# Splitting the scan of the long attention items at column 1024

## The chip, the cores and the metric

The kernel runs on the 8 cores of one Trainium2 chip. Each core works on its own two sequences of the batch of 16, and no core waits for another. The metric is the device time in microseconds of the slowest core.

## The reference

One layer: a layer norm of x, one wide projection into nine parts, stick-breaking attention with a SiLU gate, a 31-tap causal depthwise convolution with its own norm and gate, a gated sum of both branches, an output projection and a last layer norm. What matters here is the attention:

```python
D_MODEL, BATCH, SEQ = 1024, 16, 2048
Q_BLOCK, SB_HEADS, SB_HEAD_DIM = 128, 16, 64

# A[t,s] = sigmoid(l_ts) * prod_{s<j<t} (1 - sigmoid(l_tj)),  l_ts = q_t.k_s / sqrt(64),  s < t
for start in range(0, seq, Q_BLOCK):
    end = start + Q_BLOCK
    logits = jnp.einsum('bqhd,bkhd->bhqk', qf[:, start:end], kf[:, :end])
    mask = s_idx < t_idx
    log_not_beta = jnp.where(mask, jax.nn.log_sigmoid(-logits), 0.0)
    later = lax.cumsum(log_not_beta, axis=3, reverse=True) - log_not_beta
    weights = jnp.where(mask, jnp.exp(jax.nn.log_sigmoid(logits) + later), 0.0)
    outs.append(jnp.einsum('bhqk,bkhd->bqhd', weights, vf[:, :end]))
```

## The kernel before

The sequence is stored reversed, so the product over later keys becomes a running product from the first column on. An **item** is one block of 128 queries of one head against its 128 to 2048 keys. Items come in pairs (two heads, h = 0 and 1, on one pair of PE row groups), 16 pairs to a **channel group** c (two heads), from 2048 keys down to 128, and 8 channel groups to a sequence. So the attention stage is 16 channel groups in all, 512 items, of which the first 16 of each group (256 in all) are longer than 1024 keys: 2048, 1920, 1792, 1664, 1536, 1408, 1280 and 1152, twice each.

An item passes through all engines, each of which runs its own list in order:

- PE writes the logits in pieces of 512 columns (L712, and L718 for the mask) into four PSUM banks, the pieces of both heads in turn: piece 0 of h0, piece 0 of h1, piece 1 of h0, and so on. From the third piece on, a tile of other work (a projection, L620, or a block of the convolution, L690) stands ahead of each piece where one is left (`pair_steps`).
- ACT makes 1 - sigmoid of each piece into `PiX[g % 4]` (L858) and counts `s_sig`. `QK_END[g]` is the count at which item g has all its pieces. Before piece 0 it waits until POOL has finished item g - 4, which used the same buffer.
- DVE runs the product over the whole item in place, `tensor_tensor_scan` (L1042). Its second input is a zero in PSUM (`czero`).
- POOL takes the difference of neighbouring columns into `wb` in bf16 (L568). Among its items it also loads weights (`ws`, L391) and adds up the convolution's sums (L547, L550).
- SP sends `wb` through a DMA transpose into `wT` (L462). In the same queue stand the convolution's transfers, among them the four gathers `R<-u_phases` (L454).
- PE multiplies by the values three pairs later (L734), and DVE gates the result (L1034) ahead of the second item of the pair. DVE also evicts projection tiles between items (L997, L1004).

Around the scan DVE's code is this:

```python
for h in range(2):
    if h == 1:
        ...
    if P < NP:
        g = s * NI + 2 * P + h
        L = item_len(2 * P)
        ib = g % NPIX
        e.wait_ge(s_sig, QK_END[g])
        zb = bass.AP(tensor=czero.tensor, offset=czero.offset, ap=[list(czero.ap[0]), [0, L]])
        e.tensor_tensor_scan(out=PiX[ib][:, 1:L + 1], data0=PiX[ib][:, 1:L + 1], data1=zb, ...)
```

Most tiles live in one large buffer U, so the rows read `U<-U` for logits, scans, differences and transposes alike; the line tells them apart.

Of the kernel before, what the change touches and what calls it, by code (L numbers as in the profile page):

```python
# [9 lines left out]
ALU = mybir.AluOpType  # L10
# [44 lines left out]
def item_len(n):  # L55
    return (NB - ITEMS[n][1]) * 128


def pieces_of(n):
    return (item_len(n) + 511) // 512  # L60
# [101 lines left out]
QK_END = []  # L162
# [4 lines left out]
def build_program():  # L167
# [21 lines left out]
    with ExitStack() as es:  # L189
# [5 lines left out]
        def sem(name):  # L195
            return E(nc.semaphore(name))
# [20 lines left out]
        def uview(off, nelem, dt):  # L217
            if dt == BF16:
                return U[:, off // 2: off // 2 + nelem]
            return U[:, off // 2: off // 2 + 2 * nelem].bitcast(F32)  # L220
# [33 lines left out]
        PiX = [uview(24576 + i * 8208, S + 1, F32) for i in range(NPIX)]  # L254
# [6 lines left out]
        czero = po[1][:, 0:1]  # L261
# [55 lines left out]
        s_cz = sem("s_cz")  # L317
        s_qk = sem("s_qk")
        s_sig = sem("s_sig")
        s_scan = sem("s_scan")  # L320
        s_sub = sem("s_sub")
        s_wT = [sem("s_wT%d" % i) for i in range(NWT)]
# [51 lines left out]
        def barrier(e, k):  # L374
            e.drain().then_inc(s_bar, 1)
            e.wait_ge(s_bar, 5 * k)
# [553 lines left out]
        def dve_prog(e):  # L930
# [4 lines left out]
                            op0=ALU.is_le, op1=ALU.mult).then_inc(s_mask, 1)  # L935
# [14 lines left out]
            for a in range(NPH):  # L950
# [3 lines left out]
            e.tensor_copy(out=cvec[:, :].rearrange("p (i g) -> p i g", i=3),  # L954
                          in_=po[1][:, 0:128].rearrange("p (g i) -> p g i", g=NG)[:, :, 0:3].rearrange("p g i -> p i g"))
            barrier(e, 1)
            for s in range(NSEQ):
                bk = 1 + 6 * s
                e.wait_ge(s_gb, 64 * s + 32)
                for k in range(NB + 5):  # L960
                    if 0 <= k - 1 < NB:
                        g = s * NB + k - 1
# [7 lines left out]
                    if 0 <= k - 3 < NB:  # L970
                        g = s * NB + k - 3
# [6 lines left out]
                    if 0 <= k - 5 < NB:  # L978
                        g = s * NB + k - 5
# [13 lines left out]
                def dve_tile(kind, c, t4, pacc):  # L993
                    key = (s, kind, c, t4)
                    if kind == "z":
                        e.wait_ge(s_evA, EVA[key])
                        e.tensor_tensor(out=szT[c % 2][:, t4 * 512:(t4 + 1) * 512], in0=pacc,  # L997
                                        in1=sg[SGI[key] % 2][:, :], op=ALU.mult).then_inc(s_evD, 1)
                    elif kind == "uv":
                        e.wait_ge(s_acc, ACC[key])  # L1000
                        e.wait_ge(s_evA, EVA[s, "ug", c, t4])
                        if s * NCH + c:
                            e.wait_ge(s_uw, 16 * (s * NCH + c))
                        e.tensor_tensor(out=free_ap(uW, t4 * 128, [[1, 128], [NTAU, NPH]]),  # L1004
                                        in0=pacc.rearrange("p (t a) -> p t a", a=NPH),
                                        in1=sg[SGI[s, "ug", c, t4] % 2][:, :].rearrange("p (t a) -> p t a", a=NPH),
                                        op=ALU.mult).then_inc(s_evD, 1)
# [6 lines left out]
                for P in range(NP + LAG_PV):  # L1014
                    if P < NP:
                        for tile in EARLY[P]:
                            dve_tile(*tile, pj[nt % 2])
                            nt += 1
# [3 lines that stand above are left out]
                                for tile in LATE[P]:  # L1022
                                    dve_tile(*tile, pj[nt % 2])
                                    nt += 1
                            if P >= LAG_PV:
                                p = P - LAG_PV
                                c, qb, hh = ITEMS[2 * p]
                                col0 = qb * 128
                                Q = 4 * c + qb // 4
                                e.wait_ge(s_pv, s * NP + p + 1)  # L1030
                                e.wait_ge(s_evD, EVD[s, "z", c, qb // 4])
                                if Q >= 2 and qb % 4 == 0:
                                    e.wait_ge(s_gw[Q % 2], 256 * s + 16 * (Q // 2))
                                e.tensor_tensor(out=gS[Q % 2][:, (qb % 4) * 128:(qb % 4 + 1) * 128], in0=pv[:, 0:128],  # L1034
                                                in1=szT[c % 2][:, col0:col0 + 128], op=ALU.mult).then_inc(s_gate, 1)
                        if P < NP:
                            g = s * NI + 2 * P + h
                            L = item_len(2 * P)
                            ib = g % NPIX
                            e.wait_ge(s_sig, QK_END[g])  # L1040
                            zb = bass.AP(tensor=czero.tensor, offset=czero.offset, ap=[list(czero.ap[0]), [0, L]])
                            e.tensor_tensor_scan(out=PiX[ib][:, 1:L + 1], data0=PiX[ib][:, 1:L + 1], data1=zb,  # L1042
                                                 initial=1.0, op0=ALU.mult, op1=ALU.max).then_inc(s_scan, 1)
                barrier(e, bk + 3)

                e.memset(bones, 0.0).then_inc(s_bz, 1)
# [72 lines left out]
                for k in range(NB + 7):  # L1119
# [14 lines left out]
                    if 0 <= k - 1 < NB:  # L1134
                        tb = k - 1
                        g = s * NB + tb
# [6 lines left out]
                    if 0 <= k - 3 < NB:  # L1143
                        tb = k - 3
                        g = s * NB + tb
# [13 lines left out]
        block.tensor(pe_prog)  # L1159
        block.scalar(act_prog)  # L1160
        block.vector(dve_prog)
        block.gpsimd(pool_prog)
        block.sync(sp_prog)
# [33 lines left out]
```

## Time and profile before

| | us |
|---|---|
| time, median of 2 runs | 3050.34 (3010.15 and 3090.52) |
| the profiled execution, its own time | 3021.1 |
| its span on the slowest core (core 3) | 3019.5 |
| spans of the 8 cores | 2986.1 to 3019.5 |
| granted TensorE clock, mean of a core | 0.866 to 0.877 |

The profile is of one execution, on the slowest core. The attention stage takes the stretches from about 226 to 1098 us and from about 1720 to 2580 us of the span. The span and the execution's own time differ by 1.6 us.

### The profile page before, as it was taken

What the parts mean: (1) busy time and instruction counts of PE and PEld (TensorE: products, weight loads), DVE (VectorE), ACT (ScalarE), POOL (GpSimd) and SP (SyncE); (2) the same over time, 40 slices, a digit from 0 to 9 for tenths busy, and PEclk for the clock granted to TensorE, in tenths of its full rate; (3) what the DMA queues carried; (4) which work ended last, traced back from release to release, by engine and by line L of the source; (5) the groups of instructions that cost most, each with busy time, mean ns of one, the idle gap of its engine ahead of it and who ended that gap; (6) DMA issues with size and microseconds to landing.
All of it is one profiled execution on the core that took longest, in us unless ns stands there. A gap on an engine that the chain in (4) does not pass through costs nothing.

```text
span 3019.5 us, 49089 instructions; the slowest of 8 cores (2986.1 to 3019.5 us)
## 1 busy us (share of the span) xinstructions
PE 2200.0 (73%) x14792; PEld 1037.7 (34%) x14792; DVE 2130.9 (71%) x1872; ACT 1220.1 (40%) x2221; POOL 1765.2 (58%) x1085
## 2 busy tenths in 40 slices
PE   4477777767776669898606787777777766898873
PEld 3463333323333234343205433333333322343331
DVE  4749888878878753535974298788878887435668
ACT  1415444444544435422333244444444444352322
POOL 1736668667767753345543177677667668233536
PEclk9999888889888779999757888889988887899997
DMA  3467589679769877672143387598589679777322
GB/s 90 97 132 109 109 133 155 110 125 155 119 119 146 139 179 137 118 120 79 56 167 43 45 132 122 120 147 143 109 135 152 113 127 159 178 140 158 38 83 99
DMA packets 841761, 365.14 MB, mean 121 GB/s; under 512 B 764164, under 2 KB 792836, under 8 KB 841510
## 3 DMA queue, kind: packets, MB, share of 16 engines
q1 hardware_dynamic: 654310, 311.66, 48.7%
q0 software_dynamic: 187200, 50.34, 17.3%
q8 instruction: 132, 2.16, 0.3%
q14 instruction: 119, 0.97, 0.1%
HBM read 201.47 MB, written 68.16 MB: 89 GB/s over the span
## 4 chain that ended last, share of the span: by engine, by line
PE 35%; DVE 17%; issue 15%; POOL 12%; DMA 11%; SPq 6%; ACT 2%; POOLq 1%; DVEq 1%; ACTq 0%
PE po L620 11%; PE lg L620 10%; DVE U L1042 7%; POOL U L568 7%; DMA U<-U 6%; SPq L462 4%; PE po L690 3%; PE lg L662 3%; PE lg L712 2%; PE po L734 2%; SPq L454 2%; POOL R L550 2%; DVE R L1004 2%; POOL ws L391 1%; ACT U L858 1%
## 5 line engine op out<-in xcount | busy, mean ns | idle before, releaser
L1042 DVE TENSOR_TENSOR_SCAN U<-U,po 128x1536 f32<-128x1536 f32 (+15 forms) x512 | 1223.9, 2416 | 198.8 <-ACT U L858 198.4
L568 POOL TENSOR_TENSOR U<-U 128x1536 bf16<-128x1536 f32 (+15 forms) x512 | 1016.4, 2000 | 486.3 <-DVE U L1042 370.1
L858 ACT ACTIVATE U<-lg 128x512 f32<-128x512 f32 (+3 forms) x1280 | 611.7, 544 | 716.4 <-POOL U L568 506.2
L620 PE MATMUL po<-hT,ws 128*128 128x512 bf16 x2976 | 752.5, 401 | 28.5 <-DVE R L1004 12.9
L712 PE MATMUL lg<-U 64*128 64x512 bf16 (+3 forms) x1280 | 291.8, 388 | 185.2 <-ACT U L858 180.2
L620 PEld LDWEIGHTS po<-hT,ws 128*128 128x128 bf16 x2976 | 279.3, 102 | 407.9 <-issue 147.9
L734 PE MATMUL po<-U,R 128*64 128x128 bf16 x4352 | 195.8, 241 | 232.0 <-DMA U<-U 149.7
L620 PE MATMUL lg<-hT,ws 128*128 128x512 bf16 x1120 | 262.3, 390 | 38.1 <-DMA ws<-w_in 19.4
L734 PEld LDWEIGHTS po<-U,R 128*64 128x64 bf16 x4352 | 152.9, 121 | 321.4 <-issue 320.2
L391 POOL DMA_DIRECT2D ws<-w_in x144 | 130.1, 906 | 174.1 <-PE lg L620 95.6
L690 PE MATMUL po<-R 128*128 128x512 bf16 x576 | 172.1, 455 | 38.6 <-DMA R<-u_phases 21.8
L712 PEld LDWEIGHTS lg<-U 64*128 64x128 bf16 x1280 | 73.8, 94 | 355.4 <-issue 324.2
L620 PEld LDWEIGHTS lg<-hT,ws 128*128 128x128 bf16 x1120 | 111.7, 100 | 179.5 <-issue 53.9
L1004 DVE TENSOR_TENSOR R<-po,sg 128x512 bf16<-128x512 f32 x64 | 154.3, 2410 | 6.1 <-PE po L620 6.1
L649 PE MATMUL lg<-identb,U 128*128 128x128 bf16 x256 | 32.4, 306 | 160.4 <-POOL U L522 152.6
L522 POOL TENSOR_TENSOR U<-U 128x1024 bf16<-128x1024 f32 x32 | 78.4, 2454 | 117.4 <-DVE U L981 85.1
L779 PE MATMUL lg<-U 128*128 128x512 bf16 x352 | 91.3, 421 | 37.9 <-DVE R L1129 16.7
L690 PEld LDWEIGHTS po<-R 128*128 128x128 bf16 x576 | 60.1, 111 | 136.5 <-issue 98.9
L1034 DVE TENSOR_TENSOR gS<-po,U 128x128 bf16<-128x128 f32 x128 | 38.5, 301 | 90.9 <-PE po L734 90.9
L662 PE MATMUL lg<-ws,hT 128*128 128x128 bf16 x1408 | 86.5, 227 | 16.2 <-DMA ws<-w_in 13.7
L620 PE MATMUL lg<-U,ws 128*128 128x512 bf16 x352 | 88.1, 395 | 11.0 <-DVE U L1109 11.0
L591 POOL TENSOR_TENSOR U<-U 128x1024 f32<-128x1024 f32 x16 | 37.6, 2348 | 95.9 <-DVE U L1101 95.9
(137 smaller groups left out, 2705.0 us busy)
## 6 DMA issues: line engine op xcount, KB each, us to landing
ws<-w_in POOLq DMA_DIRECT2D x144, 256.0 KB, 8.3
U<-x SPq DMA_DIRECT2D x48, 512.0 KB, 4.7
R<-conv_blocks SPq DMA_DIRECT2D x64, 288.0 KB, 3.6
conv_rows<-R SPq DMA_DIRECT2D x64, 256.0 KB, 3.0
U<-conv_rows SPq DMA_DIRECT2D x64, 256.0 KB, 6.0
conv_blocks<-U SPq DMA_DIRECT2D x32, 288.0 KB, 2.9
U<-U SPq DMA_TRANSPOSE x512, 3.7
u_phases<-R SPq DMA_DIRECT2D x16, 512.0 KB, 6.3
```

What stands on the lines that cost most here:

```text
L391: e.dma_start(out=ws3[i % NWS], in_=w_spec(i).rearrange("(k p) n -> p k n", p=128)).then_inc(s_w[i % NWS], 16)
L462: e.dma_start(out=wT[g % NWT][:, 0:nblk * 128].rearrange("p (j q) -> p j q", j=nblk), in_=wb[g % NWB][:, 0:nblk * 128], transpose=True).th ...
L568: e.tensor_tensor(out=wb[g % NWB][:, 0:L], in0=PiX[g % NPIX][:, 0:L], in1=PiX[g % NPIX][:, 1:L + 1], op=ALU.subtract).then_inc(s_sub, 1)
L620: ins = e.matmul(out=acc, lhsT=wt[:, kc, :], rhs=rhs3[:, kc, t4 * 512:(t4 + 1) * 512], start=(kc == 0), stop=(kc == NCH - 1))
L662: ins = e.matmul(out=acc[:, j4 * 128:(j4 + 1) * 128], lhsT=hT3[:, kc, tb_ * 128:(tb_ + 1) * 128], rhs=wt[:, kc, :], start=(kc == 0), stop= ...
L690: ins = e.matmul(out=acc, lhsT=Wc[g % NWC][:, d * 128:(d + 1) * 128], rhs=uP[c % 2][:, t4, d:d + NTAU], start=(d == 0), stop=(d == ND - 1))
L712: ins = e.matmul(out=lq[(nqk + h) % 4][:, 0:mm], lhsT=qT[cb][hs, col0:col0 + 128], rhs=kT[cb][hs, c0:c0 + mm], start=True, stop=(arg > 0))
L734: ins = e.matmul(out=pv[hs, 0:128], lhsT=vrev3[:, qb + j, c * 128 + h * 64: c * 128 + (h + 1) * 64], rhs=wT[(g + h) % NWT][:, j * 128:(j + ...
L779: ins = e.matmul(out=PP[(2 * tb + half) % 6], lhsT=mT3[:, kc, tb * 128:(tb + 1) * 128], rhs=wo[half][:, kc, :], start=(kc == 0), stop=(kc ...
L858: e.activation(out=PiX[g % NPIX][:, 1 + arg * 512: 1 + arg * 512 + m], in_=lq[nqk % 4][:, 0:m], func=AF.Sigmoid, scale=-0.125).then_inc(s_ ...
L1004: e.tensor_tensor(out=free_ap(uW, t4 * 128, [[1, 128], [NTAU, NPH]]), in0=pacc.rearrange("p (t a) -> p t a", a=NPH), in1=sg[SGI[s, "ug", c ...
L1042: e.tensor_tensor_scan(out=PiX[ib][:, 1:L + 1], data0=PiX[ib][:, 1:L + 1], data1=zb, initial=1.0, op0=ALU.mult, op1=ALU.max).then_inc(s_sc ...
```

## The change

An item of more than 1024 keys is scanned by two instructions. The first covers columns 1 to 1024 and waits only for the first two pieces of that item. The second covers the rest, waits for all pieces and, by the new semaphore `s_half`, for the first scan; its start value is read from column 1024, which the first scan wrote (a [128, 1] operand in SBUF, where before it was the constant 1.0). Only the second counts `s_scan`, for which POOL waits. Shorter items run as before. Nothing else is touched.

```diff
+        s_half = sem("s_half")
...
+            nhalf = 0
...
                             ib = g % NPIX
+                            if L > 1024:
+                                e.wait_ge(s_sig, QK_END[g] - 2 * (pieces_of(2 * P) - 2))
+                                zb = bass.AP(tensor=czero.tensor, offset=czero.offset, ap=[list(czero.ap[0]), [0, 1024]])
+                                e.tensor_tensor_scan(out=PiX[ib][:, 1:1025], data0=PiX[ib][:, 1:1025], data1=zb,
+                                                     initial=1.0, op0=ALU.mult, op1=ALU.max).then_inc(s_half, 1)
+                            lo = 1024 if L > 1024 else 0
                             e.wait_ge(s_sig, QK_END[g])
-                            zb = bass.AP(tensor=czero.tensor, offset=czero.offset, ap=[list(czero.ap[0]), [0, L]])
-                            e.tensor_tensor_scan(out=PiX[ib][:, 1:L + 1], data0=PiX[ib][:, 1:L + 1], data1=zb,
-                                                 initial=1.0, op0=ALU.mult, op1=ALU.max).then_inc(s_scan, 1)
+                            if lo:
+                                nhalf += 1
+                                e.wait_ge(s_half, nhalf)
+                            zb = bass.AP(tensor=czero.tensor, offset=czero.offset, ap=[list(czero.ap[0]), [0, L - lo]])
+                            e.tensor_tensor_scan(out=PiX[ib][:, 1 + lo:L + 1], data0=PiX[ib][:, 1 + lo:L + 1], data1=zb,
+                                                 initial=PiX[ib][:, lo:lo + 1] if lo else 1.0,
+                                                 op0=ALU.mult, op1=ALU.max).then_inc(s_scan, 1)
```

DVE's list where one channel group ends and the next begins, before (a scan is listed as SCALAR_TENSOR_TENSOR; the last number is its length):

```order
L1042 SCALAR_TENSOR_TENSOR U<-U,po 128x128 [waits s_sig]
L1042 SCALAR_TENSOR_TENSOR U<-U,po 128x2048 [waits s_sig]
L1034 TENSOR_TENSOR gS<-po,U 128x128 [waits s_pv,s_evD]
L1042 SCALAR_TENSOR_TENSOR U<-U,po 128x2048 [waits s_sig]
L1042 SCALAR_TENSOR_TENSOR U<-U,po 128x1920 [waits s_sig]
```

The same place of DVE's list in the changed kernel, whose scans stand at L1045 (first part) and L1053:

```order
L1053 SCALAR_TENSOR_TENSOR U<-U,po 128x128 [waits s_sig]
L1045 SCALAR_TENSOR_TENSOR U<-U,po 128x1024 [waits s_sig]
L1053 SCALAR_TENSOR_TENSOR U<-U,po 128x1024 [waits s_sig,s_half]
L1036 TENSOR_TENSOR gS<-po,U 128x128 [waits s_pv,s_evD]
L1045 SCALAR_TENSOR_TENSOR U<-U,po 128x1024 [waits s_sig]
L1053 SCALAR_TENSOR_TENSOR U<-U,po 128x1024 [waits s_sig,s_half]
L1045 SCALAR_TENSOR_TENSOR U<-U,po 128x1024 [waits s_sig]
L1053 SCALAR_TENSOR_TENSOR U<-U,po 128x896 [waits s_sig,s_half]
```

Each long scan has become two that stand next to each other; the gate and the evictions keep their places, and the first part of h1 stays behind the second part of h0.

## Rows read from the trace of the kernel before

**Rows 1.** The page: costliest groups; busy us, mean ns, then idle time before and its releaser

```profile
L1042 DVE TENSOR_TENSOR_SCAN U<-U,po 128x1536 f32<-128x1536 f32 (+15 forms) x512 | 1223.9, 2416 | 198.8 <-ACT U L858 198.4
L568 POOL TENSOR_TENSOR U<-U 128x1536 bf16<-128x1536 f32 (+15 forms) x512 | 1016.4, 2000 | 486.3 <-DVE U L1042 370.1
L858 ACT ACTIVATE U<-lg 128x512 f32<-128x512 f32 (+3 forms) x1280 | 611.7, 544 | 716.4 <-POOL U L568 506.2
```

**Rows 2.** Waits over the whole span: us in total, times, longest

```profile
POOL U L568 <- DVE U L1042: 370.1, 133, 13.2
DVE U L1042 <- ACT U L858: 198.4, 70, 12.0
PE po L734 <- DMA U<-U: 149.7, 58, 8.3
```

**Rows 3.** Timeline of DVE, one channel group: start, us, then idle time and releaser

```profile
327.04 0.41 DVE L1042 TENSOR_TENSOR_SCAN U<-U,po 128x128 f32<-128x128 f32 x1
335.99 4.42 DVE L1042 TENSOR_TENSOR_SCAN U<-U,po 128x2048 f32<-128x2048 f32 x1 [8.54 <-ACT U L858]
340.32 0.27 DVE L1034 TENSOR_TENSOR gS<-po,U 128x128 bf16<-128x128 f32 x1
...
357.38 3.89 DVE L1042 TENSOR_TENSOR_SCAN U<-U,po 128x1792 f32<-128x1792 f32 x1 [1.93 <-ACT U L858]
...
377.99 6.32 DVE L1042 TENSOR_TENSOR_SCAN U<-U,po 128x1536 f32<-128x1536 f32 x2
384.23 0.26 DVE L1034 TENSOR_TENSOR R<-po,U 128x128 bf16<-128x128 f32 x1
...
402.06 0.29 DVE L1034 TENSOR_TENSOR gS<-po,U 128x128 bf16<-128x128 f32 x1 [3.48 <-PE po L734]
...
442.07 4.42 DVE L1042 TENSOR_TENSOR_SCAN U<-U,po 128x2048 f32<-128x2048 f32 x1 [8.53 <-ACT U L858]
```

**Rows 4.** Timeline of ACT and PE at the group's start

```profile
327.44 2.07 ACT L858 ACTIVATE U<-lg 128x512 f32<-128x512 f32 x4 [1.33 <-PE lg L718]
327.92 3.59 PE L620 MATMUL po<-hT,ws 128*128 128x512 bf16 x8
335.28 1.09 ACT L858 ACTIVATE U<-lg 128x512 f32<-128x512 f32 x2
```

**Rows 5.** Timeline of POOL, the same group

```profile
340.61 3.60 POOL L568 TENSOR_TENSOR U<-U 128x2048 bf16<-128x2048 f32 x1 [12.32 <-DVE U L1042]
...
346.62 6.94 POOL L568 TENSOR_TENSOR U<-U 128x2048 bf16<-128x2048 f32 x2
355.66 3.39 POOL L568 TENSOR_TENSOR U<-U 128x1920 bf16<-128x1920 f32 x1 [2.10 <-DVE U L1042]
361.47 3.17 POOL L568 TENSOR_TENSOR U<-U 128x1792 bf16<-128x1792 f32 x1 [2.43 <-DVE U L1042]
365.45 3.17 POOL L568 TENSOR_TENSOR U<-U 128x1792 bf16<-128x1792 f32 x1 [0.80 <-DVE U L1042]
...
379.57 7.95 POOL L568 TENSOR_TENSOR U<-U 128x1536 bf16<-128x1536 f32 x3
```

**Rows 6.** Timeline of SP's queue, then PE, the same group

```profile
385.74 3.77 SPq L454 DMA_DIRECT2D R<-u_phases  x4
389.67 7.83 SPq L462 DMA_TRANSPOSE U<-U  x1
400.32 1.49 PE L734 MATMUL po<-U,R 128*64 128x128 bf16 x24 [5.84 <-DMA U<-U]
```

**Rows 7.** Scans by shape, 330 to 450 us: busy, mean ns, idle before

```profile
L1042 DVE TENSOR_TENSOR_SCAN U<-U,po 128x2048 f32<-128x2048 f32 x4 | 17.7, 4416 | 17.1 <-ACT U L858 17.1
L1042 DVE TENSOR_TENSOR_SCAN U<-U,po 128x1024 f32<-128x1024 f32 x2 | 4.5, 2270 | 0.0
```

**Rows 8.** Timeline of DVE in the first norm

```profile
61.86 0.69 DVE L966 BATCH_NORM_STATS2 st<-U 128x6 f32<-128x512 f32 x1
62.47 0.68 DVE L967 BATCH_NORM_STATS2 st<-U 128x6 f32<-128x512 f32 x1
63.25 0.21 DVE L969 BATCH_NORM_AGGREGATE mv<-st 128x2 f32<-128x12 f32 x1
```

**Rows 9.** Two small DVE lines: duration ns min/median/max, starts

```profile
L974 DVE RECIPROCAL rstd<-rstd x32: 136/138/151, 56.2 to 1602.7; 128x1 f32<-128x1 f32 x32
L976 DVE SCALAR_TENSOR_TENSOR nmr<-mv,rstd x32: 159/896/901, 56.5 to 1602.9; 128x1 f32<-128x1 f32 x32
```

## The prediction

> **What bounds the kernel now.** I read the page's groups first, then the waits, then one channel group engine by engine. The groups show a ring: POOL's differences wait for DVE's scans (370.1 us), ACT's sigmoids wait for POOL's differences (506.2 us), DVE's scans wait for ACT (198.4 us) [rows 1]. No engine is full, so what counts is who is last at each place of a group. The waits add a fourth member: PE's value products wait 149.7 us for the DMA transposes [rows 2].
>
> The group from 336 to 442 us is typical: from its first scan at 335.99 to the next group's at 442.07 it takes 106.1 us [rows 3]. It has three parts.
>
> First, its start. The last short scan of the group before begins at 327.04, and then DVE is idle for 8.54 us, until the last piece of the first 2048-key item is there [rows 3]. Yet four sigmoids (pieces 0 and 1 of both heads) ran in one row from 327.44 to 329.51, and piece 1 of h0 is the third of them, so it is done near 329.0. Pieces 2 and 3 come late because PE does a tile of 3.59 us ahead of piece 2 and more ahead of piece 3, whose two sigmoids start only at 335.28 [rows 4]. POOL meanwhile waits 12.32 us for the first scan [rows 5].
>
> Second, from 336 to about 366 us DVE hands to POOL: POOL waits 2.10, 2.43 and 0.80 us for scans, and DVE itself waits 1.93 us for ACT ahead of the first 1792-key item [rows 3, 5]. After that POOL runs without a wait.
>
> Third, from about 385 us the queue on SP is last: four gathers (3.77 us), then one transpose that takes 7.83 us to issue, and PE waits 5.84 us for it [rows 6]; DVE waits 3.48 us for PE in turn [rows 3]. The rest of the group has only items that the change leaves alone.
>
> **What a split costs.** A scan of 2048 columns takes 4.416 us and one of 1024 takes 2.270 [rows 7]. Two halves are 4.540, so the fixed part of one more scan is 0.12 us. The second part must wait for the first on its own engine. The trace has such a wait in the norms: two statistics instructions with no wait between them start 0.61 us apart at a length of 0.69; the aggregate, which waits for the second, starts 63.25 - 62.47 = 0.78 us after it at a length of 0.68, so 0.10 after its end. An instruction behind a scan starts 0.09 before the scan's end (340.32 against 335.99 + 4.42) [rows 3, 8]. Between the parts the 0.10 replaces nothing, since the item's own end still overlaps with what follows. So a split costs 0.12 + 0.10 = **0.22 us** of DVE where DVE is busy, 16 times a group and 256 times in all, 56 us of DVE time. It cannot be below 0.12, as each column costs the same in either form.
>
> The Trainium skill, in "VectorE: DVE Perf Modes", section "The DRAIN you can't avoid", says that a semaphore between two Vector instructions costs nothing, as the next waits for the empty pipe anyway. By that the split would cost 0.12 us and the gain below would be about 0.9 us a group more. The statistics rows do not agree: the pitch grows from 0.61 to 0.78 with the wait, so 0.22 stands.
>
> One thing no row shows: a DVE instruction that reads a [128, 1] start value from SBUF. All scans here take a constant. The near rows are two tiny instructions: a reciprocal with one SBUF input takes 0.138 us in the median, and one with two SBUF inputs takes 0.896, at a minimum of 0.159 [rows 9]; it is the second that seems to wait for POOL. I take the scan to be like the first, since its streams stay one in SBUF and one in PSUM. The other end is 0.22 + (0.896 - 0.138) = 0.98 us a split.
>
> **What it brings, step by step through the group.** (1) The first part of the first item runs from 329.0 to 331.3 in the idle time; its cost is covered there. The second part waits until 335.99 as before, but takes 2.27 instead of 4.42: the scan ends 2.15 us earlier, and POOL starts at 338.5 in place of 340.61.
> (2) DVE is back to back for the next three items (2048 h1, 1920 twice): 3 x 0.22 = 0.66 is lost, and 1920 h1 ends 1.5 us earlier. POOL's second difference comes after its two sums, so it keeps the whole 2.15, and with it the sigmoids of the 1792 pair, which wait for it.
> (3) At 357.38 DVE waits 1.93 us for the last piece of 1792 h0. Its first 1024 columns are there by then, so the first part fills that gap. DVE's lead is now 2.15 + 1.93 - 4 x 0.22 = 3.2 us: the scan ends at 358.1, not 361.3. The last piece, 2.15 earlier at about 355.2, is in time for the second part at 356.2.
> (4) POOL follows: its difference of 1792 h0 moves from 361.47 to 358.3, that of h1 from 365.45 to 362.4, 3.0 us earlier. From here POOL is the busy one and DVE's extra cost is covered by POOL's backlog until DVE has lost it again: at 1536 h1, the ninth item behind the first, DVE's lead is 4.08 - 9 x 0.22 = 2.1 us. The scan ended about 381.4 before (377.99 + 3.4), and POOL took it up some 0.9 us later, in the row of three differences that starts at 379.57 [rows 3, 5]. So POOL's lead there is 2.1 + 0.7 = 2.8, and about 2.3 one item later.
> (5) SP's queue acts on the differences of 1536 h0 (3.0 earlier) and h1 (2.8 earlier), so gathers, the long transpose and PE's product at 400.32 move with them, by 2.3 to 3.0. DVE's further six splits (1.3 us) are paid inside the 3.48 us for which it waits there. Past it nothing is longer than before but one split (0.2 us), which the next short wait takes.
>
> So a group gives back 2.3 to 3.0 us; I take 2.7. All 16 groups start in this way: 8.53 us of idle time at 442.07, the same kind of wait in the others. 16 x 2.7 = 43 us, against the profiled execution's own 3021.1: **2978 us**. That execution stands between the two timed runs, 3010 and 3090, near the lower; 2978 is meant for an execution of its kind, 1.4% shorter. Against the median 3050 it would look like 2.4%, which I put down to the higher of the two runs.
>
> **The rivals.** *All of the lead is kept* (chance 0.13). If a split costs 0.12 and ACT's later waits are filled too, a group gives 2.15 + 1.93 = 4.1 us: 16 x 4.1 = 66, so 2955 us. For it: DVE has three such waits in a group. Against: the statistics rows.
>
> *The lead is lost at the transposes* (chance 0.22). If the 7.83 us issue and PE's 5.84 us are set by the transfers as such, and not by when the differences of the 1536 items are there, then starting earlier only lengthens the wait at 400.32. The third part then stays where it is, and what is left is at most some 0.5 us a group: 8 us, so 3013 us. For it: that wait is there in the groups, and it is the longest on PE's side. Against: the queue is fed by POOL shortly before, and was not held up before that.
>
> *The second part waits for POOL* (chance 0.13, the slower one). If the start value in SBUF makes the scan behave as the instruction with two SBUF inputs, a split costs 0.98 us. DVE's lead at 1536 h1 is 4.08 - 9 x 0.98 = -4.7, less 0.7 of slack: POOL is 4.0 us late, and 16 x 4.0 = 64 gives 3085 us. It decides from a cost of (4.08 + 0.7) / 9 = 0.53 us a split on. If POOL also had to stand still during each second part (up to 2.15 us of scan, 16 times a group), it would be over 200 us. Against: the scans ran next to POOL's differences at their full rate in every row.
>
> The Trainium skill, in "SBUF — State Buffer", section "Who interferes with whom", says that a Vector instruction with two SBUF inputs contends with a GpSimd instruction that reads SBUF, and one with at most one SBUF input does not. If a start value counts as an input, this rule gives the third rival, if not, the forecast; the row of 0.896 us agrees with its first half.
>
> *The change does not do what it says* is not open at the first item: nothing stands between the 128-key scan at 327.04 and the first part in DVE's list. It is half open later, where a tile's eviction or the gate stands ahead of the first part; that is in step (4).
>
> **How the numbers follow.** The forecast has 0.52, and the others as said. The predicted time is the forecast's. The range must hold 0.8: the forecast's own (16 x 2.3 to 3.0, with unequal groups 2965 to 2990), the transposes' case up to 3021, the full lead at 2955, and some of the slower end. I set 2950 to 3045, also because the two timed runs before are 80 us apart and the after may fall between. About 2% is what a measurement of this kernel can tell from no change: faster by more needs under 2961, which is the first rival and a little of the forecast, 0.20; slower by more needs over 3081, most of the third rival, 0.10; within, 0.70.
>
> **What would show it.** Right, if in the changed profile the first part at a group's start sits in the idle time, 1.6 us behind the 128-key scan and 4.7 us ahead of the second part; if a 1024-column part takes 2.27 us and the second starts about 0.10 us after the first; if POOL's first wait falls from 12.3 to about 10.2; if the wait of 1.93 us ahead of the 1792 item is gone; and if a group takes about 103.4 us. Wrong in the second rival's way, if PE's wait for the transposes grows by what the start gained; in the third's, if second parts take longer than their columns and the more so while POOL works.

## The result, and the profile after

The changed kernel takes 2995.91 us (median of 19 runs, 2990.04 to 3077.12), the kernel before 3051.3 us in the same comparison (median of 18, 3010.15 to 3149.54). The ratio is 0.9919, with a 95% interval of 0.9900 to 0.9937. On some 3018 us that is 24 us, where 43 us were forecast. The direction was right, and the time lies in the range of 2950 to 3045 us, which was wide enough to hold the kernel before as well. The size was a little over half of the 43 us. Against the median of 3050 us, where the forecast stood 2.4% lower, the measured 0.8% is a third.

Some executions of every kernel run longer at a lower granted TensorE clock (0.803 to 0.828 in the profile recorded with this result); they are in the medians and not in the ratios, and the rows below are from an execution without it, that of the first experiment, which is the same kernel (clock 0.865 to 0.873, spans 2970.0 to 2994.8 us; core 2 is shown). The page's groups first, as in [rows 1]; scans now stand at two lines, L1045 for first parts, L1053 for everything else:

```profile
L569 POOL TENSOR_TENSOR U<-U 128x1536 bf16<-128x1536 f32 (+15 forms) x512 | 1017.4, 2000 | 457.6 <-DVE U L1053 345.5
L859 ACT ACTIVATE U<-lg 128x512 f32<-128x512 f32 (+3 forms) x1280 | 610.4, 543 | 699.8 <-POOL U L569 477.1
L1053 DVE TENSOR_TENSOR_SCAN U<-U,po 128x512 f32<-128x512 f32 (+7 forms) x512 | 695.8, 1377 | 116.2 <-ACT U L859 90.0
L1045 DVE TENSOR_TENSOR_SCAN U<-U,po 128x1024 f32<-128x1024 f32 x256 | 586.7, 2292 | 29.3 <-ACT U L859 29.3
```

The waits over the span, as in [rows 2]:

```profile
ACT U L859 <- POOL U L569: 477.1, 230, 10.1
POOL U L569 <- DVE U L1053: 345.5, 164, 10.1
PE po L735 <- DMA U<-U: 148.4, 57, 8.7
```

The ring is the same, a little looser. DVE's wait for sigmoids fell from 198.4 to 90.0 + 29.3 = 119.3 us, yet POOL's wait for DVE fell only from 370.1 to 345.5 and comes 164 times in place of 133. In between stands DVE's own extra work: its scans are busy for 695.8 + 586.7 = 1282.5 us instead of 1223.9. PE's wait for the transposes is unchanged, 148.4 against 149.7.

DVE through the same channel group, as in [rows 3]:

```profile
328.88 0.41 DVE L1053 TENSOR_TENSOR_SCAN U<-U,po 128x128 f32<-128x128 f32 x1
330.97 2.29 DVE L1045 TENSOR_TENSOR_SCAN U<-U,po 128x1024 f32<-128x1024 f32 x1 [1.67 <-ACT U L859]
337.52 2.35 DVE L1053 TENSOR_TENSOR_SCAN U<-U,po 128x1024 f32<-128x1024 f32 x1 [4.26 <-ACT U L859]
339.78 0.27 DVE L1036 TENSOR_TENSOR gS<-po,U 128x128 bf16<-128x128 f32 x1
339.96 2.28 DVE L1045 TENSOR_TENSOR_SCAN U<-U,po 128x1024 f32<-128x1024 f32 x1
342.35 2.35 DVE L1053 TENSOR_TENSOR_SCAN U<-U,po 128x1024 f32<-128x1024 f32 x1
344.61 2.26 DVE L1045 TENSOR_TENSOR_SCAN U<-U,po 128x1024 f32<-128x1024 f32 x1
346.98 2.08 DVE L1053 TENSOR_TENSOR_SCAN U<-U,po 128x896 f32<-128x896 f32 x1
...
355.81 2.26 DVE L1045 TENSOR_TENSOR_SCAN U<-U,po 128x1024 f32<-128x1024 f32 x1
358.18 1.81 DVE L1053 TENSOR_TENSOR_SCAN U<-U,po 128x768 f32<-128x768 f32 x1
...
380.39 1.28 DVE L1053 TENSOR_TENSOR_SCAN U<-U,po 128x512 f32<-128x512 f32 x1
```

POOL in that group, as in [rows 5]:

```profile
340.07 3.60 POOL L569 TENSOR_TENSOR U<-U 128x2048 bf16<-128x2048 f32 x1 [9.30 <-DVE U L1053]
...
356.10 3.39 POOL L569 TENSOR_TENSOR U<-U 128x1920 bf16<-128x1920 f32 x1 [3.07 <-DVE U L1053]
360.20 3.17 POOL L569 TENSOR_TENSOR U<-U 128x1792 bf16<-128x1792 f32 x1 [0.71 <-DVE U L1053]
364.49 3.17 POOL L569 TENSOR_TENSOR U<-U 128x1792 bf16<-128x1792 f32 x1 [1.12 <-DVE U L1053]
...
378.63 2.77 POOL L569 TENSOR_TENSOR U<-U 128x1536 bf16<-128x1536 f32 x1
381.88 2.75 POOL L569 TENSOR_TENSOR U<-U 128x1536 bf16<-128x1536 f32 x1 [0.49 <-DVE U L1053]
385.18 2.53 POOL L569 TENSOR_TENSOR U<-U 128x1408 bf16<-128x1408 f32 x1 [0.55 <-DVE U L1053]
...
443.29 3.60 POOL L569 TENSOR_TENSOR U<-U 128x2048 bf16<-128x2048 f32 x1 [7.50 <-DVE U L1053]
```

And PE's first product behind the long transpose, as in [rows 6]:

```profile
399.30 1.49 PE L735 MATMUL po<-U,R 128*64 128x128 bf16 x24 [4.57 <-DMA U<-U]
```

To compare the two groups, count from the moment at which DVE's wait for the last piece of the first item ends: 335.99 before [rows 3], 337.52 here, so 1.53 us are subtracted. The lead is then how much earlier a thing begins:

| start of | before | after, less 1.53 | lead | forecast |
|---|---|---|---|---|
| POOL, first 2048-key item | 340.61 | 338.54 | 2.07 | 2.15 |
| POOL, 1792 h0 | 361.47 | 358.67 | 2.80 | 3.0 |
| POOL, 1536 h0 | 379.57 | 377.10 | 2.47 | 3.0 |
| POOL, 1536 h1 | 382.24 | 380.35 | 1.89 | 2.8 |
| POOL, 1408 h0 | 384.98 | 383.65 | 1.33 | 2.3 |
| PE, product after the transposes | 400.32 | 397.77 | 2.55 | 2.3 to 3.0 |

(382.24 and 384.98 lie inside the row of three differences from 379.57 of [rows 5].) The wait of 1.93 us ahead of 1792 h0 is gone, as forecast. New are POOL's waits of 0.49 and 0.55 us ahead of 1536 h1 and 1408 h0, where before it ran three differences without one. Here the lead falls from 2.8 to 1.3, and most of it comes back at the transposes. That is one group, and not a typical one, as the means below show; it can't settle the sum.

For that I use the **length of a group** from here on: the distance between the starts of POOL's first 2048-key difference in one group and in the next (in the rows above 443.29 - 340.07 = 103.22), averaged over all 14 such distances within a sequence and all 8 cores, 112 in all. It is 106.75 us before and 105.33 after: 1.42 us a group, 23 us in 16 groups, which agrees with the 24 us of the timing. The group shown, whose 103.22 us lie next to the forecast's 103.4, gained more than most.

The lead, too, is taken as a mean from here on: POOL's starts, counted from the end of the wait for the first item's last piece, over the six middle groups of each sequence and all cores, 96 in all. It is 2.07 us at the first difference, 2.66 at 1792 h0, 2.25 at 1536 h1, 1.96 at the second 1280-key difference (1280 h1), ahead of which POOL waits for the transposes, and 1.78 at the start of the next group. So POOL has 2.25 us at 1536 h1, and not the 1.89 of the group shown.

The 14 places are not alike. The two groups that open a sequence's attention are 0.5 and 0.9 us *longer* than before (mean of the cores); the other twelve are 1.8 us shorter (1.0 to 2.8). The first group's DVE rows show why. Before, core 3, where the last piece of the first item ends the wait, and where the items of 1024 keys begin:

```profile
232.39 8.73 DVE L1042 TENSOR_TENSOR_SCAN U<-U,po 128x2048 f32<-128x2048 f32 x2 [6.62 <-ACT U L858]
...
251.89 2.44 DVE L1004 TENSOR_TENSOR R<-po,sg 128x512 bf16<-128x512 f32 x1 [0.51 <-PE po L620]
...
302.63 4.19 DVE L1042 TENSOR_TENSOR_SCAN U<-U,po 128x1024 f32<-128x1024 f32 x2
```

The same two places after the change, core 2:

```profile
232.94 2.35 DVE L1053 TENSOR_TENSOR_SCAN U<-U,po 128x1024 f32<-128x1024 f32 x1 [1.71 <-ACT U L859]
...
305.26 4.19 DVE L1053 TENSOR_TENSOR_SCAN U<-U,po 128x1024 f32<-128x1024 f32 x2
```

The stretch grew from 70.24 to 72.32 us although its first item is 2.07 shorter (2.35 in place of 4.42). DVE is busy almost without a gap there and POOL waits for nearly every scan, so every one of the other 15 splits is paid in full: 72.32 - 70.24 + 2.07 + 0.51 (the one wait that vanished) = 4.66 us, or 0.31 a split. In the mean of the 16 first groups POOL's lead falls by 0.32 us with every item between 1792 h0 (2.04) and 1536 h1 (0.44).

### The profile page after: what moved, and what is told of

It reads as the page before. It is cut to its first block, busy times and chain, and to the rows that moved or that the text cites. A ratio compares the mean times of both kernels' runs of the same rounds, so it can differ in the third digit from the quotient of the medians.

```text
span 3076.9 us, 49637 instructions; the slowest of 8 cores (3032.9 to 3076.9 us)
## 1 busy us (share of the span) xinstructions
PE 2331.2 (76%) x14572; PEld 1083.4 (35%) x14792; DVE 2183.5 (71%) x2128; ACT 1220.5 (40%) x2221; POOL 1767.0 (57%) x1085
## 4 chain that ended last, share of the span: by engine, by line
PE 45%; DVE 17%; issue 11%; POOL 9%; DMA 9%; SPq 5%; ACT 2%; DVEq 1%; POOLq 1%; ACTq 0%
PE po L621 17%; PE lg L621 13%; DMA U<-U 6%; POOL U L569 6%; DVE U L1045 4%; DVE U L1053 3%; PE lg L663 3%; SPq L463 3%; PE lg L713 3%; DVE R L1006 3%; PE po L735 3%; PE po L691 2%; SPq L455 2%; ACT U L859 1%; PE po L663 1%
## 5 line engine op out<-in xcount | busy, mean ns | idle before, releaser
L621 PE MATMUL po<-hT,ws 128*128 128x512 bf16 x2846 | 777.9, 424 | 38.7 <-issue 13.2
L1053 DVE TENSOR_TENSOR_SCAN U<-U,po 128x512 f32<-128x512 f32 (+7 forms) x512 | 695.5, 1376 | 116.6 <-ACT U L859 90.5
L1045 DVE TENSOR_TENSOR_SCAN U<-U,po 128x1024 f32<-128x1024 f32 x256 | 586.7, 2292 | 29.2 <-ACT U L859 29.2
L621 PEld LDWEIGHTS po<-hT,ws 128*128 128x128 bf16 x2976 | 290.1, 105 | 432.8 <-issue 304.3
L735 PE MATMUL po<-U,R 128*64 128x128 bf16 x4352 | 204.8, 248 | 233.2 <-DMA U<-U 157.4
L621 PE MATMUL lg<-hT,ws 128*128 128x512 bf16 x1102 | 296.2, 429 | 38.1 <-DMA ws<-w_in 19.1
L691 PE MATMUL po<-R 128*128 128x512 bf16 x538 | 160.7, 448 | 45.2 <-DMA R<-u_phases 19.4
L780 PE MATMUL lg<-U 128*128 128x512 bf16 x342 | 103.3, 467 | 31.2 <-DVE R L1141 12.8
L621 PE MATMUL lg<-U,ws 128*128 128x512 bf16 x352 | 100.6, 438 | 3.6 <-DVE U L1121 3.6
L1079 DVE TENSOR_TENSOR R<-po,U 128x512 bf16<-128x512 f32 x40 | 27.7, 692 | 104.9 <-PE po L621 93.2
```

Of the source, the lines that this page charges most:

```text
L621: ins = e.matmul(out=acc, lhsT=wt[:, kc, :], rhs=rhs3[:, kc, t4 * 512:(t4 + 1) * 512], start=(kc == 0), stop=(kc == NCH - 1))
L691: ins = e.matmul(out=acc, lhsT=Wc[g % NWC][:, d * 128:(d + 1) * 128], rhs=uP[c % 2][:, t4, d:d + NTAU], start=(d == 0), stop=(d == ND - 1))
L735: ins = e.matmul(out=pv[hs, 0:128], lhsT=vrev3[:, qb + j, c * 128 + h * 64: c * 128 + (h + 1) * 64], rhs=wT[(g + h) % NWT][:, j * 128:(j + ...
L780: ins = e.matmul(out=PP[(2 * tb + half) % 6], lhsT=mT3[:, kc, tb * 128:(tb + 1) * 128], rhs=wo[half][:, kc, :], start=(kc == 0), stop=(kc ...
L1045: e.tensor_tensor_scan(out=PiX[ib][:, 1:1025], data0=PiX[ib][:, 1:1025], data1=zb, initial=1.0, op0=ALU.mult, op1=ALU.max).then_inc(s_half, 1)
L1053: e.tensor_tensor_scan(out=PiX[ib][:, 1 + lo:L + 1], data0=PiX[ib][:, 1 + lo:L + 1], data1=zb, initial=PiX[ib][:, lo:lo + 1] if lo else 1. ...
```

## The experiments

Ten runs follow. "A split" is one item's scan cut in two. Each kernel is the one before with a list of cut positions per item, except where said; m is an item's number in its channel group (0: 2048 h0, 1: 2048 h1, 4: 1792 h0, 15: 1152 h1 is the last long one), and a part waits for the pieces that hold its columns. The changed kernel is the case `[1024]` for every long item:

```diff
+def cuts(n):
+    m = n % 32
+    long = item_len(n) > 1024
+    return [1024] if long else []
...
+                            edges = [0] + cuts(2 * P + h) + [L]
+                            for lo, hi in zip(edges, edges[1:]):
+                                e.wait_ge(s_sig, QK_END[g] - 2 * (pieces_of(2 * P) - (hi + 511) // 512))
+                                if lo:
+                                    e.wait_ge(s_half, nhalf)
```

Results, with ratios to the kernel before on the same chip and the mean group length:

| kernel | what is split | ratio (95%) | group, us | gain |
|---|---|---|---|---|
| before | nothing | 1 | 106.75 | |
| e1 | all 16, the change | 0.990 (0.9877 to 0.9923) | 105.33 | 1.42 |
| e2 | 2048 h0 alone | 0.9865 (0.9835 to 0.9895) | 103.99 | 2.76 |
| e3 | 2048 h0, 1792 h0 | no interval | 103.53 | 3.22 |
| e10 | the same kernel again | 0.986 (0.9815 to 0.9906) | 103.30 | 3.45 |
| e4 | the other 14 | 1.0073 (1.0042 to 1.0105) | 108.29 | -1.54 |
| e5 | all 16, constant start value | 0.9887 (0.9846 to 0.9928) | 105.22 | 1.53 |
| e6 | as e5, no wait between parts | 0.9813 (0.976 to 0.9866) | 103.27 | 3.48 |
| e7 | 2048 h0 in three, 1792 h0 | 0.980 (0.9749 to 0.9852) | 103.29 | 3.46 |
| e8 | both 2048, interleaved, 1792 h0 | 0.9804 (0.9762 to 0.9846) | 102.95 | 3.80 |
| e9 | as e8, h0 in three | 0.9797 (0.9762 to 0.9832) | not compared | |

The same kernel, traced twice as e3 and e10, gives group lengths 0.23 us apart, so a difference of that size between two kernels shows nothing. e5 and e6 leave the product over the first 1024 columns out of the second part; their outputs are off by that, and only their times are read.

### The change once more (no edit)

> The changed kernel once more, for a profile whose clock is like that of the profile before. Theory A (each split costs DVE more than the 0.22 us that the prediction took, and the lead is eaten before the transposes): ratio 0.992, a split costs 0.30 to 0.33 us from first part to next instruction, and the lead on the kernel before, counted from the end of the wait for the first item's last piece, falls from about 2.8 us at the first 1792-key item to under 2 us at the last 1536-key difference on POOL. Theory B (the lead is lost at the transposes): the lead on POOL at the 1536-key items is still 2.5 us or more and vanishes only at the product that waits for the transpose.

Measured: 3002.55 us (median of 4), ratio 0.990. It repeats the result; its trace is the one shown above. The lead at the last 1536-key difference lies between the two theories: under 2 us in the group shown, 2.25 in the mean, with a further 0.3 lost by the time the transposes are through.

### Which splits bring, and which cost

The change sorted by item. First only the item at a group's start:

```diff
-    return [1024] if long else []
+    return [1024] if m == 0 else []
```

> Only the first 2048-key item of a group is split. Theory A: nothing eats the 2.15 us, a group gains 2.1 us, 16 x 2.1 = 34 us, ratio 0.989. Theory B: the lead is lost at the transposes as in the change, ratio 0.992 or nearer to 1.

Measured: 2995.1 us (median of 4), ratio 0.9865, a gain of 2.76 us a group. One split of the sixteen brings more than all of them. DVE at the start of the group, core 7:

```profile
327.08 2.29 DVE L1054 TENSOR_TENSOR_SCAN U<-U,po 128x1024 f32<-128x1024 f32 x1 [1.68 <-ACT U L865]
332.90 2.35 DVE L1054 TENSOR_TENSOR_SCAN U<-U,po 128x1024 f32<-128x1024 f32 x1 [3.53 <-ACT U L865]
335.16 0.27 DVE L1042 TENSOR_TENSOR gS<-po,U 128x128 bf16<-128x128 f32 x1
335.34 8.45 DVE L1054 TENSOR_TENSOR_SCAN U<-U,po 128x2048 f32<-128x2048 f32 x2
```

The first item is done 2.35 us after its last piece, against 4.42 before [rows 3], and the next two scans take 8.45 us again. That is 2.07 us at the start; the group gains 0.7 more than that. It gains this by 1792 h0: the mean lead there is already 2.90, with that item unsplit, and 2.76 are left at the next group. POOL's wait for DVE's scan of that item is 1.40 us in the mean, where it was 2.28 before. Why DVE's wait for ACT ahead of the scan shrinks without a split was not followed.

Then the two items ahead of which DVE had waited [rows 3]:

```diff
-    return [1024] if long else []
+    return [1024] if m in (0, 4) else []
```

> Only the two items ahead of which DVE waited for ACT are split: the first 2048-key and the first 1792-key item. Theory A: lead 2.15 + 1.93 - 0.32 = 3.8 us less what POOL does not follow, so 3.0 to 3.7 us a group, 48 to 59 us, ratio 0.981 to 0.984. Theory B: no better than the first alone, 0.989 to 0.992.

Measured: 3002.35 us as a median of 4 runs that scatter widely (2970.59 to 3090.71), which gave no interval, and 3.22 us a group in the trace. POOL, core 6, whose wait for the last piece ends at 335.60:

```profile
357.31 3.17 POOL L575 TENSOR_TENSOR U<-U 128x1792 bf16<-128x1792 f32 x1 [0.71 <-DVE U L1054]
...
375.42 2.77 POOL L575 TENSOR_TENSOR U<-U 128x1536 bf16<-128x1536 f32 x1
378.57 2.75 POOL L575 TENSOR_TENSOR U<-U 128x1536 bf16<-128x1536 f32 x1 [0.38 <-DVE U L1054]
381.54 2.54 POOL L575 TENSOR_TENSOR U<-U 128x1408 bf16<-128x1408 f32 x1 [0.23 <-DVE U L1054]
```

Against before the leads are 3.77 at 1792 h0, 3.76 at 1536 h0, 3.28 at 1536 h1 and 3.05 at 1408 h0. Up to 1792 h0 this is nearly the whole 2.15 + 1.93. In the mean the lead is 3.63 at 1792 h0 and still 3.61 at 1536 h1, where the change falls from 2.66 to 2.25 on the same way. Against e2 the second split adds 0.73 at 1792 h0, since part of the wait of 1.93 us goes without it. The timing was taken again, in a later comparison:

> The run with two items split once more, since it had too few undisturbed runs for an interval. From its groups of 103.5 us against 106.75: 16 x 3.2 = 51 us, ratio 0.983.

Measured: 2969.95 us (median of 5), ratio 0.986 (0.9815 to 0.9906). Its middle is a little above what I expected, and the timing alone does not tell it from e2; the group length, 0.46 us shorter in e3 and 0.69 in e10, does so only as a mean.

The complement, the 14 other splits:

```diff
-    return [1024] if long else []
+    return [1024] if long and m not in (0, 4) else []
```

> The other 14 long items of a group are split, and not those two. Theory A: of the nine splits up to the last 1536-key item the first three fall into the wait of 1.93 us, the other six cost 6 x 0.32 - 0.7 = 1.2 us a group on POOL, 19 us, ratio 1.006. Theory B: the transposes cover this too, ratio 1.000.

Measured: 3049.35 us (median of 10), ratio 1.0073, 1.54 us a group lost; the interval is wholly above 1. DVE in core 0, then POOL:

```profile
339.71 4.42 DVE L1054 TENSOR_TENSOR_SCAN U<-U,po 128x2048 f32<-128x2048 f32 x1 [7.53 <-ACT U L865]
344.05 0.27 DVE L1042 TENSOR_TENSOR gS<-po,U 128x128 bf16<-128x128 f32 x1
344.23 9.10 DVE L1054 TENSOR_TENSOR_SCAN U<-U,po 128x1024 f32<-128x1024 f32 x4
```

```profile
383.50 2.77 POOL L575 TENSOR_TENSOR U<-U 128x1536 bf16<-128x1536 f32 x1
386.74 2.75 POOL L575 TENSOR_TENSOR U<-U 128x1536 bf16<-128x1536 f32 x1 [0.47 <-DVE U L1054]
390.04 2.53 POOL L575 TENSOR_TENSOR U<-U 128x1408 bf16<-128x1408 f32 x1 [0.55 <-DVE U L1054]
```

Counted from 339.71, POOL reaches 1536 h0 in 43.79 us (before 43.58) and 1408 h0 in 50.33 (before 48.99): 0.2 us late, then 1.3. In the mean it is 0.77 late at 1536 h0 and 0.86 at 1536 h1. POOL's two waits of 0.47 and 0.55 us are those that the change has too, 0.49 and 0.55. The parts add up: 3.22 from two splits and -1.54 from fourteen make 1.68, against 1.42 for all sixteen.

### What a split costs

Two kernels take the price apart. In the first the second part starts from a constant instead of the column that the first part wrote:

```diff
-                                                           initial=PiX[ib][:, lo:lo + 1] if lo else 1.0, op0=ALU.mult, op1=ALU.max)
+                                                           initial=1.0, op0=ALU.mult, op1=ALU.max)
```

> As the change, but the second part starts from the constant 1.0 and not from column 1024 (the product over the first 1024 columns is left out of the second part). Theory A (0.32 us a split: 0.12 fixed, some 0.10 of the wait on its own engine, some 0.08 of reading the start value from SBUF): a second part of 1024 columns takes 2.27 in place of 2.35 us, a split costs 0.24, the lead at the last 1536-key item is 0.7 us larger, ratio 0.986 to 0.989 against 0.991 for the change. Rival (the start value costs nothing, the second part is longer for another reason): still 2.35 us and 0.991.

Measured: 2994.63 us (median of 4), ratio 0.9887. The second also has no wait for the first part:

```diff
-                                if lo:
-                                    e.wait_ge(s_half, nhalf)
```

> As the one before, and the wait for the first part is left out too, which nothing needs when the start is a constant (the carry over column 1024 is left out again). Theory A: a split costs only what one more scan costs, 0.03 to 0.12 us, the group gains 2.5 to 3.5 us, ratio 0.982 to 0.986. Rival (the wait on its own engine is free, since the next instruction waits for the empty pipe anyway): the same split cost and ratio as with the wait.

Measured: 3015.69 us (median of 4, the fastest 2966.96), ratio 0.9813. The price is read where DVE is back to back, over 2048 h1 and 1920 h0 together, so two splits. Before (unsplit):

```profile
340.50 8.46 DVE L1042 TENSOR_TENSOR_SCAN U<-U,po 128x2048 f32<-128x2048 f32 x2
```

With a constant start value and the wait:

```profile
342.44 8.98 DVE L1054 TENSOR_TENSOR_SCAN U<-U,po 128x1024 f32<-128x1024 f32 x4
```

With neither:

```profile
336.45 8.54 DVE L1052 TENSOR_TENSOR_SCAN U<-U,po 128x1024 f32<-128x1024 f32 x4
```

In the changed kernel the same four scans run from 339.96 to 346.98 + 2.08 = 349.06, so 9.10 us, as in e4. Per split: one more instruction 0.04 us ((8.54 - 8.46) / 2), the wait for the own engine 0.22 ((8.98 - 8.54) / 2), the start value from SBUF 0.06 ((9.10 - 8.98) / 2), together **0.32 us**. The first groups of the sequences give the same prices: POOL's lead falls per item, from 1792 h0 to 1536 h1, by 0.32 us in the change, 0.26 with the constant and 0.04 with neither (mean of 16 groups each). In the wait's price is the overlap that is lost with it: an instruction without such a wait starts 0.09 us before the scan ahead of it ends [rows 3], the second part with it 342.35 - (339.96 + 2.28) = 0.11 after, much as between the statistics and the aggregate of [rows 8], where it was 0.10.

The start value did not make the scan wait for POOL. The second part of 2048 h1 ran 2.35 us from 342.35, beside POOL's difference from 340.07 to 343.67 and the sum that follows it, and the one at 337.52 ran the same 2.35 beside nothing on POOL.

### More of the idle time

If only splits ahead of a wait pay, more of that kind should help. First a third part, since piece 2 of the first item is ready well before piece 3:

```diff
-    return [1024] if m in (0, 4) else []
+    return [1024, 1536] if m == 0 else [1024] if m == 4 else []
```

> The first 2048-key item in three parts (1024, 512, 512), the first 1792-key item in two, nothing else split. Theory A alone (every lead is kept to the next group): the first item ends 3.2 instead of 2.1 us earlier, 1.1 us a group more than the run with two items split, ratio 0.977 to 0.980. Theory C (from a lead of 3 us on, the queue of transposes holds the rest back): no more than that run, ratio 0.982 to 0.985, with PE's and POOL's waits for the transposes longer by the difference.

Measured: 2969.28 us (median of 4), ratio 0.980. DVE, core 7:

```profile
328.88 1.28 DVE L1054 TENSOR_TENSOR_SCAN U<-U,po 128x512 f32<-128x512 f32 x1 [0.47 <-ACT U L865]
331.92 1.28 DVE L1054 TENSOR_TENSOR_SCAN U<-U,po 128x512 f32<-128x512 f32 x1 [1.76 <-ACT U L865]
...
338.37 4.15 DVE L1054 TENSOR_TENSOR_SCAN U<-U,po 128x1920 f32<-128x1920 f32 x1 [0.65 <-ACT U L865]
...
358.37 3.62 DVE L1054 TENSOR_TENSOR_SCAN U<-U,po 128x1664 f32<-128x1664 f32 x1 [1.27 <-ACT U L865]
```

After the last piece only 1.28 us of scan is left. But new waits for ACT stand ahead of the first 1920-key item (0.65) and a 1664-key item (1.27): DVE now comes to them before their sigmoids. The group is 0.24 us shorter than in e3 and no shorter than in e10, so of the further 1.07 given at the start no gain is shown. In the mean the lead is 4.03 at 1792 h0, 0.4 more than e3's; by 1280 h1 it is 3.54, against 3.33 in e3 and 3.55 in e10, and at the next group 3.38 against 3.31 and 3.52.

Then both heads' first parts ahead of the last part of h0, as the sigmoids of both heads come in the same row:

```diff
+                                if h == 0:
+                                    scan(g, L, 0, 1024, None)
+                                    k0 = nhalf
+                                    scan(g + 1, L, 0, 1024, None)
+                                    scan(g, L, 1024, L, k0)
+                                else:
+                                    scan(g, L, 1024, L, k0 + 1)
```

> Both 2048-key items and the first 1792-key item are split, and the first part of the second item stands ahead of the last part of the first, in the idle time. DVE gets 2.0 us more lead behind the first item. Theory A alone: POOL's waits of 2.10 and 0.7 us ahead of the second 1920-key and the first 1792-key item shrink, 1 to 2 us a group more than with two items split, ratio 0.973 to 0.979. Theory C: no more than that run, 0.982 to 0.985.

Measured: 2972.95 us (median of 5), ratio 0.9804. DVE, core 2:

```profile
326.98 4.47 DVE L1024 TENSOR_TENSOR_SCAN U<-U,po 128x1024 f32<-128x1024 f32 x2 [1.67 <-ACT U L865]
333.81 2.35 DVE L1024 TENSOR_TENSOR_SCAN U<-U,po 128x1024 f32<-128x1024 f32 x1 [2.37 <-ACT U L865]
...
340.26 4.16 DVE L1024 TENSOR_TENSOR_SCAN U<-U,po 128x1920 f32<-128x1920 f32 x1 [1.66 <-ACT U L865]
```

Two more microseconds of scan lie in the idle time, and 1.66 of them return as a wait ahead of the 1920-key item. Last, both together, h0's rest in two parts of 512:

> The run with both first parts in the idle time, with the first 2048-key item's rest in two parts of 512. Theory A (a group gives back the lead that POOL has when the 1280-key difference starts, less 0.32 us for each split where DVE is busy): 1.1 us a group more at the start, of which new waits for ACT take about half, as with three parts alone: ratio 0.975 to 0.980, against 0.980. If the transposes hold it back from here on: no better than 0.980.

Measured: 2959.68 us (median of 6), ratio 0.9797. The wait ahead of the same item, core 4 (granted clock of the cores 0.835 to 0.848 here, 0.872 to 0.877 in e8's trace):

```profile
338.01 4.16 DVE L1024 TENSOR_TENSOR_SCAN U<-U,po 128x1920 f32<-128x1920 f32 x1 [2.73 <-ACT U L865]
```

It is longer again; how much of that the third part makes, and how much the lower clock, no trace here shows. e7, e8 and e9 came out at 0.980 where I expected middles of 0.973 to 0.980. What is given at the start is taken up in two places: at the next sigmoids, and again at the transposes, where e8's mean lead falls from 4.01 to 3.66. In the twelve middle places e8 gains 3.57 us, against 3.31 and 3.52 of e3 and e10; only in the first group of each sequence, where POOL does not wait for transposes at that place, does it bring clearly more (5.16 against 2.64 and 3.04). They are about 2% faster than the kernel before and, by the ratios of separate comparisons (0.980 against 0.9919), about 1% faster than the change; their intervals overlap, so none of them is the proven best. e9 has the lowest median, and in the comparison that it shares with e10 its four lowest times of six, 2956.80 to 2961.20 us, all lie below the lowest of e10's five, 2967.38.

## Why the prediction was partly wrong

*What bounds the kernel, and step (1)*: right in the main. The first part sits 330.97 - 329.29 = 1.7 us behind the 128-key scan, and 4.3 us ahead of the second (forecast 1.6 and 4.7). POOL starts 2.07 us earlier against the last piece, not 2.15, since the second part takes 2.35 and not 2.27. POOL's wait fell from 12.32 to 9.30, by more than forecast, but it also ended its own group later; the 2.07 is the cleaner number.

*Step (3)*: the 1.93 us wait is gone, as forecast, and in e3 the lead grows from 2.07 to 3.77 there. But the split of that item is not what brings all of it: e2, which leaves it whole, has 2.90 at that place in the mean, and e3 3.63.

*What a split costs*: **this is the step that failed, as a size.** The forecast had 0.12 for one more scan + 0.10 for the wait = 0.22 us; measured are 0.32. The start value, taken at nothing, costs 0.06, and the rest is 0.26 and not 0.22. The floor of 0.12 was wrong too: without the wait the two parts overlap, and e6 pays 0.04. The Trainium skill, in "VectorE: DVE Perf Modes", section "The DRAIN you can't avoid", has a semaphore between two Vector instructions cost nothing, measured there with eight copies; for these scans the runs do not agree, with 8.98 against 8.54 us for the same four. The same section says that a next op that is not held starts earlier, and with that the rows agree: 0.09 us before its predecessor's end without a wait [rows 3].

*Step (4)* followed the lead through nine splits, 4.08 - 9 x 0.22 = 2.1 us of lead for DVE at 1536 h1. With the measured price it is 4.08 - 9 x 0.32 = 1.2. The rows of the group shown give: before, that scan ended at about 381.4, 45.4 after the last piece; now at 380.39 + 1.28 = 381.67, 44.15 after; so 1.26. For DVE in this group the bookkeeping was right and its price wrong. POOL, which is what the group follows, loses less: in the mean its lead is 2.66 at 1792 h0 against 3.0, and 2.25 at 1536 h1 against 2.8. So 0.55 of the 0.9 us that twelve of the fourteen places fall short (1.8 against 2.7) are gone by 1536 h1, and the rest goes behind it, which is step (5). That 2.7 - 0.9 gives just the 1.8 measured is luck. The mean leads on POOL, us:

| | 1792 h0 | 1536 h1 | 1280 h1 | next group |
|---|---|---|---|---|
| forecast | 3.0 | 2.8 | 2.3 to 3.0 | 2.7 |
| e1, the change | 2.66 | 2.25 | 1.96 | 1.78 |
| e5, constant start | 2.92 | 2.61 | 1.78 | 1.83 |
| e6, and no wait | 3.77 | 3.73 | 3.42 | 3.57 |
| e2, 2048 h0 alone | 2.90 | 2.87 | 2.81 | 2.76 |
| e3 (e10) | 3.63 (3.63) | 3.61 (3.62) | 3.33 (3.55) | 3.31 (3.52) |
| e4, the other 14 | -0.44 | -0.86 | -1.29 | -1.29 |

*"All 16 groups start in this way"* was the second error, a smaller one. All start so, but in the first group of each sequence DVE is last through the whole length and not only to 366 us, so the splits that the forecast called covered were paid too, at 0.32 each, and the two groups lose 0.5 and 0.9 us. With 1.8 in twelve and -0.7 in two, the mean is 1.4. The cost was assumed covered by POOL's backlog, and in these groups there is none.

*Step (5)*: right in its direction, too hopeful in its size. The transposes and PE's product move with the differences, by 2.55 us in the group shown. But the forecast had nothing lost past them, and in the mean the change loses 0.3 us of lead from 1536 h1 to 1280 h1 and 0.2 more to the next group. POOL's wait for transposes around the 1408- and 1280-key items is 3.76 us a group before and 3.65 after (mean of all 128 groups), 3.73 in e2, 3.90 in e3 and 4.00 in e8. In e5 it is 4.15, and its lead falls by 0.8 us there. Single waits scatter, up to about 8 us before and after.

*The rivals.* That all of the lead but 0.5 us is lost at the transposes (3013 us) is refuted by those waits and by e2, which gains 2.76 us a group. A part, 0.1 to 0.8 us, is lost there in every kernel. The second part waiting for POOL (3085 us) is refuted by its length, 2.35 us with and without POOL at work. Of the Trainium skill's rule in "SBUF — State Buffer", section "Who interferes with whom", the forecast's reading holds here: a [128, 1] start value does not act as a second SBUF input of the scan. Whether the 0.896 us of [rows 9] is such a case was not tested. The full lead (2955 us) needs a split at 0.12 us; e6, whose splits cost 0.04, shows what that would bring: 3.48 us a group, not 4.1. Of its mean lead, 3.77 at 1792 h0, another 0.3 go at the transposes.

*What stays open.* e5 saves the 0.06 us of the start value at each split, but its group is only 0.11 us shorter than e1's, less than the same kernel differs from itself. The saving is there at first: at 1536 h1 e5's mean lead is 0.36 us larger. It is gone by 1280 h1, where POOL waits for the transposes. e6 gives 1.95 us more for 0.22 x 9 = 2.0 of cost and keeps it past the same place. Why the transposes take back the one and not the other was not settled, nor which transfer sets them.

## What to carry to other kernels

Split an instruction only where its engine is seen to stand idle for the late half of its input; elsewhere the split is a cost that is paid wherever that engine is last, and here one well placed split did more than sixteen. Price a split with everything that it needs (the wait for the own engine was two thirds of 0.32 us) and multiply by all of them before the point where the lead is read. Look at more than one turn of a loop: here the first turn had another bound than the rest, and the turn read first lost and regained a lead in a way that the mean does not show.

## What the runs showed of the hardware

- Over 2048 h1 and 1920 h0 together, one more scan costs 0.04 us when it does not wait for the scan before it (8.54 against 8.46 us for two more), and the wait for a semaphore that this scan sets costs 0.22 us (8.98 against 8.54 for two).
- A start value read from SBUF costs a scan 0.06 us (9.10 against 8.98 for two), and the scan takes the same 2.35 us beside a busy POOL and an idle one.
